# Routing and gather of an expert-choice layer: a copy of x with its interleaved columns apart, two experts gathered in front, fewer routing operations

## The chip, the cores and the metric

The kernel runs on one core of a Trainium2 chip, as one launch. The metric is device microseconds of that core. The kernel before took 2193.86 us as the median of three runs (2193.86, 2193.86 and 2196.22).

## The reference

Two models of two layers each run one after the other on 256 tokens of width 1024, all in f32. The first model (differential attention, a gated delta rule, an MLP) is not touched by the change. A layer of the second is

```python
xn = rms_norm_2(h, attn_norm[l])
... # three kinds of attention on xn @ w_in[l], each normalised, then joined to o
h = h + o @ w_out[l]
h = h + expert_choice_ffn(rms_norm_2(h, ffn_norm[l]), w_router[l], w_gate[l], w_up[l], w_down[l])
```

and its second part is the subject here:

```python
def expert_choice_ffn(xn, w_router, w_gate, w_up, w_down):
    cap = EC_CAPACITY * S // N_EXPERTS                      # 2 * 256 // 16 = 32
    aff = softmax(xn @ w_router)                            # 256 tokens x 16 experts
    g, idx = top_k(aff transposed, cap)                     # each expert takes its 32 best tokens
    xs = xn[idx]                                            # 16 x 32 x 1024
    hid = silu(xs @ w_gate) * (xs @ w_up)                   # every expert has its own 1024x1024 weights
    y = (hid @ w_down) * g
    return zeros.at[idx].add(y)                             # tokens that no expert took stay zero
```

## The kernel before

**Weights.** The three matrices of an expert are 4 MB each, so one layer's experts are 201 MB. They come in blocks of 2 MB, which the SyncE queue (SP) issues one after the other in the order of a list made at build time. A block goes into a slot of a ring of five or, in the first experts, into memory that has no other use any more ("spots": `late`, `combine`, `more`, `dispatch`, `outputs`, `rest`, `hT`). `first_blocks` (L426) lists these first blocks; an entry is kind of weights, expert, part and spot. Ahead of a block SP waits until its place is free: for a spot that is an event of the attention (L3013 and after), for a slot it is `let_go`, the matmul that read the block before. A block that waits holds up all that stand behind it.

**Routing.** `z_route` on TensorE multiplies the transposed, not yet normalised x (`hT`) with the router's weights; the scores stand in two PSUM banks, one per tile of 128 tokens. VectorE (L2321 and after) takes each token's maximum off; ScalarE takes the exponential, scaled with `rstd`, the factor of the norm; VectorE sums and divides. TensorE transposes the 16 scores of each token to 16 rows of 256, and there VectorE finds 32 maxima by four rounds of `max` (8 at a time) and `match_replace`, which writes -1 in their place. What is below zero is chosen. This flag goes back through a transpose (`sel`); a triangular matmul counts how many tokens were chosen ahead of each (`slot`). Comparing the count with 0 to 31 gives `Pm`, a matrix of tokens by (expert, place) with `rstd` where an expert takes a token and zero elsewhere.

**Gather.** `gather` on TensorE multiplies x with `Pm`: x is the stationary operand, in groups of 128 of its columns, and the result are the gathered tokens, transposed, as the experts need them. The columns of a group lie four apart: group c is `x4[:, t, c // 4, :, c % 4]`, so that the weights can be loaded in pieces that are contiguous in memory. `Pm0` and `xs0` are experts 0 to 3, `Pm` and `xs1` the other twelve; these are gathered by `rest()`, which runs after the third expert's gate and up. VectorE and ScalarE scale half of the results each with the norm's gain on the way out of PSUM.

**Experts.** In `experts` TensorE runs over steps s: `gate_up(s)`, the weighted sum back into tokens (`scatter`) of expert s - 2, `down(s - 1)` and `hidden(s)`. After the last expert VectorE adds the sums to x (`x_out`, four operations of 128x512).

**Spares.** `SPARE` (L239) names places where TensorE works off matmuls with the identity (256 columns, results not used) ahead of a wait, and how many in layer 0 and 1: two behind the scores (`aff`), six ahead of the chosen tokens' transposes (`chosen`), one ahead of the gather (`Pm0`).

The order on each engine is the order in which its function is written; the engines wait for one another by semaphores (`P`, `V`, `A` are those of TensorE, VectorE and ScalarE).

## Time and profile before

| | us |
|---|---|
| median of three runs | 2193.86 |
| the profiled execution | 2191.11 |
| its span, from first to last instruction | 2189.7 |
| TensorE busy | 1883.1 (86%) |
| VectorE busy | 912.5 (42%) |
| ScalarE busy | 634.5 (29%) |
| mean of the DMA over the span | 282 GB/s |

A busy share is a mean over very different stretches: two layers of the first model, then twice an attention followed by 16 experts. The page's slices (a fortieth of the span, 54.7 us) tell them apart. The expert layers are the two stretches where the DMA's row stays near 427 GB/s. TensorE's weight loads are shown apart from its matmuls, and overlap them.

### The profile page before, as it was taken

Reading aid. Unit: us, or ns where it says so; the run is one execution under the profiler, and the core shown is the slowest. Engines: PE = TensorE matmul, PEld = TensorE weight load, DVE = VectorE, ACT = ScalarE, POOL = GpSimd, SP = SyncE. Lnnn points to the kernel's source line nnn. Section 1 sums busy time; section 2 is a strip of 40 time slices with the busy share of each in tenths; the row PEclk is TensorE's granted clock in tenths of the full one; section 3 lists DMA queues with packets and bytes.
Section 4 is the critical chain, followed back from the end, with each engine's and each line's share of the span. In section 5 each row is a group of like instructions: output and inputs, shape, how many; then the busy total and the mean of one; then the engine's idle time right before and its main releaser. Section 6 shows DMA issues by size and latency. Waiting matters only on the chain.

```text
span 2189.7 us, 31044 instructions
## 1 busy us (share of the span) xinstructions
PE 1883.1 (86%) x12852; PEld 1254.5 (57%) x12852; DVE 912.5 (42%) x1536; ACT 634.5 (29%) x1098; POOL 43.2 (2%) x46
## 2 busy tenths in 40 slices
PE   6999999999999999999899766666798997666666
PEld 3887888987888889988655322112275652212212
DVE  3675576645576676646753100000068520000001
ACT  3244235535245235534441100000055310000001
POOL 0001000000002000000000000000000000000000
PEclk9999999999999999999999988788899998878788
DMA  9565348556533354554558999999983789999997
GB/s 335 217 231 193 117 154 309 192 192 233 190 138 133 120 187 156 193 192 82 220 215 350 429 426 427 427 426 428 419 270 120 307 366 425 428 426 426 427 427 325
DMA packets 119750, 617.50 MB, mean 282 GB/s; under 512 B 18448, under 2 KB 21434, under 8 KB 86586
## 3 DMA queue, kind: packets, MB, share of 16 engines
q1 hardware_dynamic: 119034, 613.85, 70.8%
q8 instruction: 103, 1.69, 0.3%
q10 hardware_dynamic: 576, 1.66, 0.2%
q14 instruction: 37, 0.30, 0.0%
HBM read 614.44 MB, written 1.05 MB: 281 GB/s over the span
## 4 chain that ended last, share of the span: by engine, by line
PE 60%; DMA 27%; DVE 8%; ACT 2%; issue 1%; SPq 0%; POOL 0%; DVEq 0%; ACTq 0%
PE pb L706 57%; DMA ring<-in_w_up_dram 18%; DMA ar<-in_w_up_dram 4%; DMA hT<-in_w_up_dram 3%; PE pb L709 2%; DVE ar L1640 2%; DVE ar L1648 2%; DMA ring<-in_w_down_dram 1%; DMA ring<-in_ada_w_dram 1%; DVE small L1656 1%; DVE ar L1644 1%; DVE ar L1652 1%; ACT ar L2442 1%; DVE small L1644 0%; ACT hp L2442 0%
## 5 line engine op out<-in xcount | busy, mean ns | idle before, releaser
L706 PE MATMUL pb<-ring,ar 128*32 128x512 f32 (+2 forms) x2144 | 407.0, 734 | 179.9 <-DMA ring<-in_w_up_dram 101.6
L706 PE MATMUL pb<-ar 64*64 64x64 f32 (+10 forms) x3752 | 460.9, 371 | 75.7 <-DMA ring<-in_w_up_dram 69.2
L2446 ACT COPY ar<-pb 128x512 f32<-128x512 f32 (+2 forms) x195 | 112.8, 579 | 916.5 <-PE pb L706 865.4
L1652 DVE COPY ar<-pb 128x512 f32<-128x512 f32 (+5 forms) x98 | 58.7, 599 | 734.2 <-PE pb L706 721.3
L706 PEld LDWEIGHTS pb<-ar 64*64 64x64 f32 (+5 forms) x3752 | 214.7, 144 | 241.7 <-issue 224.2
L706 PEld LDWEIGHTS pb<-ring,ar 128*32 128x32 f32 (+1 forms) x2144 | 105.5, 133 | 394.9 <-issue 385.7
L706 PE MATMUL pb<-hT,ring 128*128 128x256 f32 x1024 | 235.4, 386 | 0.4 <-ACT ar L2442 0.4
L706 PEld LDWEIGHTS pb<-hT,ring 128*128 128x128 f32 x1024 | 193.0, 192 | 33.6 <-issue 7.8
L1640 DVE TENSOR_TENSOR ws<-ring,ws 128x1024 fp32r<-128x1024 f32 x128 | 156.9, 1226 | 123.9 <-ACT ws L2446 122.1
L706 PE MATMUL pb<-hs,ws 128*128 128x256 f32 x1536 | 186.0, 283 | 3.7 <-ACT aux L2446 1.5
L706 PEld LDWEIGHTS pb<-hs,ws 128*128 128x128 f32 x1536 | 184.7, 192 | 5.6 <-ACT aux L2446 1.7
L706 PE MATMUL pb<-ws,h1s 128*128 128x512 f32 x768 | 175.8, 390 | 0.0
L2446 ACT CAST ws<-ring 128x1024 fp32r<-128x1024 f32 x128 | 134.2, 1048 | 127.3 <-PE pb L706 123.4
L706 PEld LDWEIGHTS pb<-ws,h1s 128*128 128x128 f32 x768 | 144.0, 188 | 30.8 <-issue 1.0
L706 PE MATMUL pb<-wp,hp 128*128 128x512 f32 (+1 forms) x636 | 140.0, 378 | 3.5 <-DVE wp L1640 1.6
L706 PEld LDWEIGHTS pb<-wp,hp 128*128 128x128 f32 x636 | 113.6, 188 | 28.6 <-DVE wp L1640 4.4
L709 PEld LDWEIGHTS pb<-c,ar 128*128 128x128 f32 (+3 forms) x620 | 73.3, 155 | 66.6 <-issue 39.2
L709 PE MATMUL pb<-c,ar 128*128 128x128 f32 (+3 forms) x620 | 92.9, 285 | 21.3 <-DMA c<-in_c_dram 9.2
L1640 DVE TENSOR_TENSOR wp<-ring,wp 128x1024 fp32r<-128x1024 f32 (+1 forms) x53 | 61.2, 1155 | 54.7 <-ACT wp L2446 53.2
L1648 DVE SCALAR_TENSOR_TENSOR ar<-ar,pb 128x256 f32<-128x256 f32 (+1 forms) x84 | 40.7, 485 | 66.4 <-ACT ar L2442 59.3
L2446 ACT CAST wp<-ring 128x1024 fp32r<-128x1024 f32 (+1 forms) x53 | 52.5, 991 | 53.8 <-PE pb L706 52.5
L706 PE MATMUL pb<-ring,hT 128*128 128x512 f32 x128 | 58.5, 600 | 0.3 <-DVE ar L1648 0.3
(168 smaller groups left out, 1648.0 us busy)
## 6 DMA issues: line engine op xcount, KB each, us to landing
ring<-in_w_down_dram SPq DMA_DIRECT2D x46, 2048.0 KB, 28.2
ring<-in_w_gate_dram SPq DMA_DIRECT2D x42, 2048.0 KB, 28.6
ring<-in_w_up_dram SPq DMA_DIRECT2D x42, 2048.0 KB, 23.4
ring<-in_w_mlp_dram SPq DMA_DIRECT2D x32, 2048.0 KB, 7.8
ring<-in_w_in_dram SPq DMA_DIRECT2D x27, 2048.0 KB, 9.2
ring<-in_ada_w_dram SPq DMA_DIRECT2D x24, 2048.0 KB, 7.9
ar<-in_w_gate_dram SPq DMA_DIRECT2D x12, 2048.0 KB, 27.8
ar<-in_w_up_dram SPq DMA_DIRECT2D x12, 2048.0 KB, 23.9
```

Of the source, the lines that this page charges most:

```text
L706: return e.matmul(o, l, r, start=start, stop=stop)
L709: return e.transpose(o, i, ident[0:i.shape[0], 0:i.shape[0]])
L1640: return e.tensor_tensor(o, i0, i1, op)
L1644: return e.tensor_scalar(o, i, s1, s2, op0, op1)
L1648: return e.scalar_tensor_tensor(out=o, in0=i0, scalar=s, in1=i1, op0=op0, op1=op1)
L1652: return e.tensor_copy(o, i)
L1656: return e.tensor_reduce(o, i, AX.X, op)
L2442: return e.activation(o, i, fn, scale=scale, **kw)
L2446: return e.copy(o, i)
```

## The change

It has five parts.

1. ScalarE writes a copy of x, `xG`, in four operations (`x_apart`), in which the 128 columns of a group lie side by side. Three of them are queued ahead of the exponentials, one behind. The gather takes its stationary operand from this copy. `x_out` adds the experts' sums to the copy and writes x. The memory of x itself so becomes half of spot `hT`, whose block now also waits for the fourth copy operation.
2. The gather ahead of the first expert covers experts 0 and 1 alone. `second()` gathers experts 2 and 3, behind the first expert's gate and up.
3. Routing operations are merged: the maximum goes into the exponential as a bias, the exponential also makes the sum, the comparison with zero is made on the transposed flags, the counts are compared with 1 to 32, and each step that makes `Pm` takes both tiles of tokens at once.
4. Seven spares instead of six at `chosen`, three instead of one at `Pm0`.
5. The block of spot `rest` is issued ahead of that of `more`, and waits for the last scores of the attention (`s2`, 15) instead of the eighth of its products with v (`pv2`, 7).

```diff
-    two["iota"] = np.broadcast_to(np.arange(32), (128, 32))
+    two["iota"] = np.broadcast_to(np.arange(1, 33), (128, 32))
...
-    ("aff",): (2, 2), ("chosen",): (6, 6), ("Pm0",): (1, 1),
+    ("aff",): (2, 2), ("chosen",): (7, 7), ("Pm0",): (3, 3),
...
-                     more=[ar[:, 18432:22528]], hT=[ar[:, 22528:24576], hT[:, :]],
+                     more=[ar[:, 18432:22528]], hT=[hT[:, :], x[:, :]],
...
+        xG = v4(zone(22528, 2048), 2, 2, 4)
...
                 e.wait_ge(*V("Pm0", l))
+                e.wait_ge(*A("x_apart", l, 3))
 
                 def gather(c, e0, n, pb, o):
                     for t in range(2):
-                        m = mm(pb[:, o:o + 32 * n], x4[:, t, c // 4, :, c % 4],
+                        m = mm(pb[:, o:o + 32 * n], xG[:, t, c // 4, c % 4, :],
                                Pm[:, t, e0:e0 + n].rearrange("p e s -> p (e s)"), t == 0, t == 1)
                     return m
                 for h in range(2):
                     k, pb = bank("xs0", l, h)
                     for c in range(4 * h, 4 * h + 4):
-                        m = gather(c, 0, 4, pb, 128 * (c % 4))
+                        m = gather(c, 0, 2, pb, 64 * (c % 4))
...
+                def second():
+                    e.wait_ge(*V("Pm", l))
+                    k, pb = bank("xs_b", l)
+                    for c in range(8):
+                        m = gather(c, 2, 2, pb, 64 * c)
+                    m.then_inc(*P.up("xs_b", l))
...
+                    if x_ == 2:
+                        e.wait_ge(*V("xs_b", l))
...
                         gate_up(s)
+                    if s == 0:
+                        second()
...
-                        tt(xs_, xs_, pb[:, :], ALU.add).then_inc(*V.up("x", site, l, n))
+                        apart = xG[:, t, h].rearrange("p c q -> p q c")
+                        tt(v4(xs_, 128), apart, v4(pb[:, :], 128), ALU.add).then_inc(*V.up("x", site, l, n))
...
-                for t in range(2):
-                    m = ts(aff[:, t, :], ps("router", l, t)[:, 0:16], mx[:, t:t + 1], None, ALU.subtract)
-                    m.then_inc(*(V.up("logits", l) if t else step()))
+                stt(mx, mx, -1.0, rstd[:, :], ALU.mult, ALU.mult).then_inc(*V.up("logits", l))
                 e.wait_ge(*A("aff_e", l, 1))
-                reduce(smv, aff, ALU.add).then_inc(*step())
...
-                ts(rt1_, rt0, 0.0, None, ALU.is_lt).then_inc(*V.up("chosen", l))
                 e.wait_ge(*P("sel", l))
-                copy(sel, v4(ps("sel", l)[:, 0:32], 2)).then_inc(*V.up("sel", l))
+                ts(sel, v4(ps("sel", l)[:, 0:32], 2), 0.0, None, ALU.is_lt).then_inc(*V.up("sel", l))
...
-                ts(pm, pm, -1.0, None, ALU.add).then_inc(*step())
...
+                def selecting(e0, n, name):
+                    P4 = Pm[:, :, e0:e0 + n]
+                    tt(P4, bc(K2("iota").unsqueeze(1).unsqueeze(1), [128, 2, n, 32]),
+                       bc(pm3[:, :, e0:e0 + n].unsqueeze(3), [128, 2, n, 32]), ALU.is_equal).then_inc(*step())
+                    tt(P4, P4, bc(rstd[:, :].unsqueeze(2).unsqueeze(2), [128, 2, n, 32]), ALU.mult).then_inc(*V.up(name, l))
...
+            def x_apart(l, n):
+                t, h = n // 2, n % 2
+                act(xG[:, t, h], x4[:, t, h].rearrange("p q c -> p c q"), ACT.Copy).then_inc(*A.up("x_apart", l, n))
+
             def experts(l):
+                e.wait_ge(*P("stat", l, 7))
+                for n in range(3):
+                    e.wait_ge(*V("x", "out2", l, n))
+                    x_apart(l, n)
                 e.wait_ge(*V("logits", l))
                 for t in range(2):
-                    act(aff[:, t, :], aff[:, t, :], ACT.Exp, scale=rstd[:, t:t + 1]).then_inc(*A.up("aff_e", l, t))
...
+                    act(aff[:, t, :], ps("router", l, t)[:, 0:16], ACT.Exp, bias=S("r_mx", 2)[:, t:t + 1], scale=rstd[:, t:t + 1],
+                        accum=S("r_sm", 2)[:, t:t + 1]).then_inc(*A.up("aff_e", l, t))
+
+                e.wait_ge(*V("x", "out2", l, 3))
+                x_apart(l, 3)
...
+                    elif spot == "rest":
+                        e.wait_ge(*P("s2", l, 15))
...
                     elif spot == "hT":
                         e.wait_ge(*P("router", l))
+                        e.wait_ge(*A("x_apart", l, 3))
```

The instructions of VectorE in the first layer's routing, before, from the last round of the search for the maxima to the first two experts' weights (`ar` is the working memory, `pb` a PSUM bank, `small` small results; x2 stands for two of a kind in a row):

```order
L2341 MATCH_REPLACE ar<-ar 16x256
L1644 TENSOR_SCALAR ar<-ar 16x256
L1652 COPY ar<-pb 128x32
L1640 TENSOR_TENSOR small<-pb,ar 128x32
L1644 TENSOR_SCALAR small<-small 128x32
L1640 TENSOR_TENSOR ar<-ar,small 128x128 x2
L1644 TENSOR_SCALAR ar<-ar,rstd 128x128 x2
L1640 TENSOR_TENSOR ar<-ar,small 128x384 x2
L1644 TENSOR_SCALAR ar<-ar,rstd 128x384 x2
L1644 TENSOR_SCALAR ar<-pb,small 128x128 x4
```

And the same place on VectorE in the changed kernel, whose line numbers are some 13 higher:

```order
L2352 MATCH_REPLACE ar<-ar 16x256
L1657 TENSOR_SCALAR ar<-pb 128x32
L1653 TENSOR_TENSOR small<-pb,ar 128x32
L1653 TENSOR_TENSOR ar<-ar,small 128x2x64
L1653 TENSOR_TENSOR ar<-ar,rstd 128x2x64
L1653 TENSOR_TENSOR ar<-pb,small 128x4x64
L1653 TENSOR_TENSOR ar<-ar,small 128x2x448
L1653 TENSOR_TENSOR ar<-ar,rstd 128x2x448
L1653 TENSOR_TENSOR ar<-pb,small 128x8x64
```

The comparison with zero has moved into the place of the copy, and between the slots (`small<-pb,ar`) and the matrix of the experts gathered first stand two operations where five stood. The scaling of the first gathered half now comes ahead of the other experts' matrix.

TensorE before, from the spares at `chosen` through the gather to the second expert's gate and up (`c` holds the identity, `ring` the weights):

```order
L706 MATMUL pb<-c 128x256 x6
L709 MATMUL pb<-c,ar 128x16 x2
L706 MATMUL pb<-ar 128x16
L706 MATMUL pb<-ar,c 128x16
L706 MATMUL pb<-ar 128x16
L706 MATMUL pb<-c 128x256
L706 MATMUL pb<-ar,x 128x128 x16
L706 MATMUL pb<-ring,ar 32x512 x18
```

The same on TensorE in the changed kernel, down to the gather of experts 2 and 3:

```order
L707 MATMUL pb<-c 128x256 x7
L710 MATMUL pb<-c,ar 128x16 x2
L707 MATMUL pb<-ar 128x16
L707 MATMUL pb<-ar,c 128x16
L707 MATMUL pb<-ar 128x16
L707 MATMUL pb<-c 128x256 x3
L707 MATMUL pb<-ar 128x64 x16
L707 MATMUL pb<-ring,ar 32x512 x18
...
L707 MATMUL pb<-ar 128x64 x16
L710 MATMUL pb<-c,ar 128x128 x4
L707 MATMUL pb<-ar 32x512 x30
```

The gather no longer reads x, its 16 matmuls have 64 columns, and 16 more stand behind the first expert's gate and up, ahead of the transposes of its hidden values (`128x128 x4`).

ScalarE in the changed kernel around the exponentials (`128x16 x2`):

```order
L2454 ACTIVATE hT<-pb,small 128x256 x2
L2454 ACTIVATE ar<-x 128x512 x3
L2454 ACTIVATE ar,small<-pb,small,rstd 128x16 x2
L2454 ACTIVATE ar<-x 128x512
L2454 ACTIVATE ar<-pb,small 128x64 x4
```

The four rows with `ar<-x` and the `small` that the exponentials write are new.

## Rows read from the trace of the kernel before

**Rows 1.** The page's slices: what the DMA engines moved, GB/s in 40 slices.

```profile
GB/s 335 217 231 193 117 154 309 192 192 233 190 138 133 120 187 156 193 192 82 220 215 350 429 426 427 427 426 428 419 270 120 307 366 425 428 426 426 427 427 325
```

**Rows 2.** Windows: us, busy PE, PEld, DVE, ACT, POOL, granted clock, DMA share, GB/s.

```profile
1165.00:1170.00 5.00, 5.00 (x45) 2.08 (x48) 0.00 (x0) 1.47 (x4) 0.00 (x0) 1.00 0.00 0
1170.00:1175.00 5.00, 4.29 (x40) 1.50 (x36) 0.15 (x1) 0.97 (x2) 0.00 (x0) 1.00 0.91 315
```

**Rows 3.** The chain of waits, first layer: start, us, what.

```profile
1158.21 14.78 PE pb L706 x96
...
1218.73 13.37 DMA ring<-in_w_up_dram
```

**Rows 4.** The timeline of the first layer's routing and gather.

```profile
1147.85 0.51 DVE L1644 TENSOR_SCALAR ar<-pb,small 128x16 f32<-128x16 f32 x2
1148.39 0.65 ACT L2442 ACTIVATE ar<-ar,rstd 128x16 f32<-128x16 f32 x2 [2.60 <-DVE ar L1644]
...
1150.13 4.01 PE L706 MATMUL pb<-c 128*128 128x256 f32 x12
...
1154.66 0.28 DVE L1644 TENSOR_SCALAR ar<-ar 16x256 f32<-16x256 f32 x1
...
1156.26 0.68 PE L706 MATMUL pb<-c 128*128 128x256 f32 x2
...
1156.67 0.18 DVE L1644 TENSOR_SCALAR small<-small 128x32 f32<-128x32 f32 x1
1156.89 0.62 DVE L1640 TENSOR_TENSOR ar<-ar,small 128x128 f32<-128x128 f32 x2
1157.54 0.61 DVE L1644 TENSOR_SCALAR ar<-ar,rstd 128x128 f32<-128x128 f32 x2
...
1158.21 7.74 PE L706 MATMUL pb<-ar,x 128*128 128x128 f32 x32 [1.27 <-DVE ar L1644]
...
1165.87 4.06 PE L706 MATMUL pb<-ring,ar 128*32 128x512 f32 x34
```

**Rows 5.** The timeline of the same places in the second layer.

```profile
1738.14 5.25 PE L706 MATMUL pb<-c 128*128 128x256 f32 x12
...
1742.66 0.28 DVE L1644 TENSOR_SCALAR ar<-ar 16x256 f32<-16x256 f32 x1
...
1746.53 7.73 PE L706 MATMUL pb<-ar,x 128*128 128x128 f32 x32 [1.27 <-DVE ar L1644]
...
1754.19 4.06 PE L706 MATMUL pb<-ring,ar 128*32 128x512 f32 x34
```

**Rows 6.** The timeline of ScalarE, first layer, ahead of the exponentials.

```profile
1134.24 0.63 ACT L2442 ACTIVATE ar<-x 128x512 f32<-128x512 f32 x1 [6.29 <-DVE x L1648]
1134.77 0.19 ACT L2442 ACTIVATION_READ_ACCUMULATOR ar<-x 128x1 f32 x1
...
1144.81 0.98 ACT L2442 ACTIVATE hT<-pb,small 128x256 f32<-128x256 f32 x2 [1.22 <-PE pb L709]
```

**Rows 7.** The timeline of TensorE: router, transposes of x, later gather of twelve.

```profile
1141.88 1.85 PE L706 MATMUL pb<-wrt,hT 128*128 128x16 f32 x16
...
1143.59 1.19 PE L709 MATMUL pb<-c,x 128*128 128x128 f32 x8
...
1196.47 10.59 PE L706 MATMUL pb<-ar,x 128*128 128x384 f32 x32
```

**Rows 8.** Windows of 1 us within the first layer's gather.

```profile
1161.00:1162.00 1.00, 1.00 (x6) 1.00 (x6) 0.00 (x0) 0.00 (x0) 0.00 (x0) 0.50 0.58 238
...
1164.00:1165.00 1.00, 1.00 (x6) 1.00 (x6) 0.00 (x0) 0.00 (x0) 0.00 (x0) 1.00 0.00 0
```

**Rows 9.** The timeline of SP's queue: first and last of 11 issues.

```profile
1169.57 0.33 SPq L3035 DMA_DIRECT2D ring<-in_w_gate_dram  x1
...
1196.02 0.33 SPq L3035 DMA_DIRECT2D ar<-in_w_gate_dram  x1
```

**Rows 10.** The timeline of VectorE: first of the last layer's four additions.

```profile
2179.73 0.69 DVE L1640 TENSOR_TENSOR x<-x,pb 128x512 f32<-128x512 f32 x1 [1.22 <-PE pb L706]
```

More of the change, by code:

```diff
@@ L89 @@
     "group": "stat g_sum xg",
-    "route": "router logits aff_e aff affT chosen sel slot Pm0 Pm xn xs0 xs1 PA PW",
+    "route": "router logits aff_e aff affT chosen sel slot Pm0 Pm xn xs0 xs_b xs1 PA PW x_apart",
     "norm": "root normed",
@@ L424, in program @@
         blocks, order = {}, []
-        first_blocks = (("gu", 0, 0, None), ("gu", 0, 1, None), ("gu", 0, 2, None), ("gu", 2, 1, "late"), ("gu", 1, 0, "combine"), ("gu", 1, 1, "more"),
-                        ("gu", 1, 2, "dispatch"), ("gu", 0, 3, "outputs"), ("gu", 1, 3, "rest"), ("down", 0, 0, None), ("down", 0, 1, None),
+        first_blocks = (("gu", 0, 0, None), ("gu", 0, 1, None), ("gu", 0, 2, None), ("gu", 2, 1, "late"), ("gu", 1, 0, "combine"), ("gu", 1, 3, "rest"), ("gu", 1, 1, "more"),
+                        ("gu", 1, 2, "dispatch"), ("gu", 0, 3, "outputs"), ("down", 0, 0, None), ("down", 0, 1, None),
                         ("gu", 2, 0, "hT"))
@@ L1492, in z_route @@
                     for t in range(2):
-                        psum.until(psum.at["router", l, t], V, "logits", l)
+                        psum.until(psum.at["router", l, t], A, "aff_e", l, t)
             def experts(l):
@@ L2348, in experts, with gathered @@
                 tt(pm3, v4(ps("slot", l)[:, 0:32], 2), sel, ALU.mult).then_inc(*V.up("slot", l))
[L2349 to L2359 removed]
+                def selecting(e0, n, name):
[3 more added lines that the diff above has]
+                    tt(P4, P4, bc(rstd[:, :].unsqueeze(2).unsqueeze(2), [128, 2, n, 32]), ALU.mult).then_inc(*V.up(name, l))
+                def gathered(to, c0, nc, src):
+                    shape = [128, nc, to.shape[2]]
+                    return tt(to[:, c0:c0 + nc, :], v4(src, nc), bc(fncol[l][:, c0:c0 + nc].unsqueeze(2), shape), ALU.mult)
+                selecting(0, 2, "Pm0")
                 e.wait_ge(*P("xs0", l, 0))
[L2361 to L2363 removed]
+                gathered(xs0[:, :, 0:64], 0, 4, ps("xs0", l, 0)[:, 0:256]).then_inc(*V.up("xs0", l, 0))
+                selecting(2, 14, "Pm")
+                e.wait_ge(*P("xs_b", l))
+                gathered(xs0[:, :, 64:128], 0, 8, ps("xs_b", l)[:, :]).then_inc(*V.up("xs_b", l))
                 def rest():
```

29 lines of the change are left out of this document (9 added, 20 removed).

## The prediction

> **What bounds the kernel now.** I read the page's slices first, and of them the row of what the DMA engines moved [rows 1]. From about slice 22 on the kernel is in its expert layers, and nearly every slice moves 426 to 428 GB/s, whatever PE does beside it: the stream of expert weights sets the time there. A block of 2 MB (2,097,152 bytes) at 427 GB/s takes 4.91 us. One hole per layer belongs to this change, just ahead of the plateau, and the windows show the first: from 1165 to 1170 us PE is busy all the time and the DMA moves nothing; from 1170 to 1175 it moves 315 GB/s, which is 3.7 us at the full rate, so it comes back at about 1171.3 [rows 2]. All places for blocks are full then, and the first comes free when the first expert's matmuls have read it. The chain of waits says what the hole hangs on: one unbroken piece of PE of 14.78 us from 1158.21, and from 1218.73 pieces of DMA [rows 3]. So the end of a layer moves with the moment at which the first expert's gate and up matmuls start. I call it the start: 1165.87 in the first layer, 1754.19 in the second [rows 4, 5]. Ahead of it stands a chain of small operations, which the timeline gives one by one [rows 4]. In these rows one f32 matmul stands as two, and I count rows.
>
> **The change part by part.**
>
> *Routing up to the selection.* Two subtractions (0.51) go, and one operation on 128x2 comes; the nearest row is 0.18 for 128x32, so 0.33 is saved. The two exponentials (0.65) gain a read of the accumulator each: in the rows of ACT such a read of 0.19 begins 0.54 after the start of an operation of 0.63, so it adds 0.10 to 0.19 [rows 6]. Two cost 0.20 to 0.38; I take 0.30. The sum on DVE behind them (0.18 and a step of 0.03) goes. Together 0.24 earlier. The comparison on 16x256 (0.28 and 0.03) leaves the chain too, since it moves into the place of a copy behind the transposes. So these could start 0.55 earlier [rows 4].
>
> *Seven spares for six.* A spare is a matmul with an identity that PE works off while it waits; the transposes stand behind them in its queue. At the full clock a row takes 0.33 for 384 columns (10.59 for 32) and so 0.22 for the 256 of a spare [rows 7]. Six spares (12 rows) take 4.01 in the first layer, 5.25 in the second. First layer: fourteen rows, starting 0.24 earlier, are issued by 1149.89 + 4.01 + 0.44 = 1154.34; the selection's transposes came at about 1154.99 and would now at 1154.44: no cost. Second: the twelve bind already, since the comparison ends at 1742.94 and the spares at 1743.39 [rows 5]. Two rows more cost 0.44 at the full clock, 0.9 at half; less the 0.24 of the earlier start, 0.2 to 0.6 later. I take 0.25.
>
> *Behind the slots.* The operation at 1156.67 goes, and two pairs on 128x128 (0.62 and 0.61) become two operations of half the total size. From 1156.67 to the gather at 1158.21 is 1.54; two operations of 0.31 with their steps make about 0.70: 0.84 saved. But three spares instead of one stand ahead of the gather: six rows at 0.22 are 1.3, from 1156.26 less 0.55, and end at 1157.0, 0.2 behind the operands. So the gather starts 1.2 earlier. In the second layer the same steps give 0.25 - 0.84 + 0.2: 0.4 earlier [rows 4, 5].
>
> *The gather.* Now its 32 rows with 128 moving columns take 7.66 to the start (0.24 each) in either layer. Moving does not bind them: 128 columns need 0.11 at the rate above. PE's clock does not either: six rows fall in the microsecond at granted clock 0.5, and six in the one at 1.0 [rows 8]. What is left is the fetch of the stationary operand, which is x with a step of four elements. The nearest row with a contiguous one of that size is the router: 16 rows in 1.85, 0.116 each [rows 7]. With the copy apart, and 64 moving columns, I take 0.116 for all 32: 3.75 instead of 7.66, 3.9 saved per layer. Bounds: 0.116 and 0.24.
>
> *Experts 2 and 3.* Their 32 rows, 3.7 us, move behind the first expert's gate and up, in front of all that releases later blocks. The stock of blocks hides them: the queue issues 11 from 1169.57 to 1196.02 and then none until 1218.73 [rows 3, 9]. These carry 11 x 4.91 = 54.0 us, from 1171.3 to 1225.3; the next, with the 1.7 from issue to traffic of the first, would flow from 1220.4. The slack is 4.9, and 3.7 fits: no cost. Without that cover it is 3.7 per layer. The selection of the other 14 experts on DVE runs beside the matmuls of the first.
>
> *The copy.* Four ACT operations on 128x512; the nearest row is 0.63. Three stand ahead of the exponentials. ACT's last work before them ends at 1145.79 [rows 6]; with steps 3 x 0.66 ends at 1147.8, and the exponentials are ready at 1148.06: hidden by 0.3. The fourth stands behind them and ends near 1149.7, well before the gather; the block that takes x's place waits for it, some 12 us before the hole.
>
> *The last addition of a layer* reads the copy with a step of 512 bytes: four operations of 0.69 on the path [rows 10]. I take no cost; bounds are nothing and twice the time, 2.8 per layer.
>
> The Trainium skill (Advanced Engine Details and Errata, SBUF Cachelines) has lines of 16 bytes in SBUF, and a penalty for an access that meets another line each time. That speaks for the gather's gain and against the copy and the addition, which read so after the change; the sum by it is the first rival's. The trace agrees for PE's gather in part: eight transposes with the same strided x take 1.19, or 0.15 each against 0.24 [rows 7].
>
> *The block of place "rest"* is issued ahead of another and at an earlier event. All places are full before the hole in either order, so the queue only empties sooner: nothing.
>
> **Sum.** First layer 1.2 + 3.9 = 5.1, second 0.4 + 3.9 = 4.3, together 9.4. The profiled execution took 2191.11 (span 2189.7), so 2181.7 on its basis; it lies 2.75 below the median of the runs, 2193.86, and from that I get 2184.5.
>
> **The rivals.**
>
> *Strided reads slow ACT and DVE too.* With a fixed part of about 0.2 as in the small operations, at twice the time per element a copy takes 1.06; three end at 1149.05, 1.0 after the exponentials are ready; four additions take 2.0 more, less idle time between them some 1.6. Per layer 2.6, in all 5.2: 2189.7. At twice the whole durations it is 2192. For it: the gather's pace, 1.8 ns per stationary element. Against: the transposes fetch 128 elements in 0.15 at most, 1.2 ns each, which is no more than ACT and DVE take now (0.63 and 0.69 for 512).
>
> *The lower clock.* The first half of the gather in the first layer ran at 0.5. There a contiguous fetch may take 2 x 0.116; if half of the rows meet it, 1.9 per layer is lost: 2188.3; if all, 3.7: 2191.9. Against: PE had stood idle between slots and gather, and the new spares fill that.
>
> *Slower: the second gather runs the stock dry.* If the step is not the cause and a row keeps 0.24, the first gather gains nothing and the second takes 7.7, 2.8 more than the slack of 4.9. The place is the issue at 1218.73, and it decides from 4.9 / 32 = 0.153 per row. Per layer 2.8 lost against 1.2 and 0.4 gained: 2193.86 + 4.0 = 2197.9. For it: the transposes, faster with the same step. Against: moving, clock and a wait are excluded, and the router's fetch of the same size takes half.
>
> **How the numbers follow.** My forecast 0.62; the lower clock 0.13, mostly the milder form; strided reads 0.15; dry stock 0.07; 0.03 for others. My case alone lies between 2182 and 2187. The range goes from 2181.5 to 2191.0: it takes in the milder clock and the strided reads by element, and leaves out the dry stock, the low clock throughout and whole doubling. Below 0.2% (4.4 us) a measurement can't tell this kernel from no change. Faster by more: my case, the milder clock and a third of the strided case, 0.74; within: the rest of these, 0.18; slower 0.08.
>
> **What would show it.** In the profile after: 32 rows with 64 columns ahead of the start in some 3.7 us, starts near 1160.8 and 1749.9, the hole's end as much sooner; exponentials at about 1148.1 (after 1148.4 the copies are not hidden); the four additions at 0.69; the gap in the issues ending about 1217 and no drop of the GB/s behind it. A start that is earlier with a layer's end unmoved would make the argument from the DMA wrong; a gather at 0.2 or more per row, that of the fetch.

## The result: 0.15% faster, a third of what was forecast

The changed kernel takes 2190.66 us (median of 20 runs) against 2194.14 for the kernel before (20 runs): a ratio of 0.9985, with a 95% interval of 0.9979 to 0.9991. So it gains 3.3 us by the ratio (the two medians lie 3.5 apart), where 9.4 were forecast. The time lies inside the range, the gain does not come near the forecast's.

The spans of the two profiled executions (2191.4 now, 2189.7 before) don't show this: the one of the changed kernel reached the router of the first expert layer 3.25 us later, and that distance arose in the first 130 us of the program, which the change does not touch. So I compare stretches that begin at the router's second half.

The timeline of the changed kernel, the same places as [rows 4], with the ScalarE rows between:

```profile
1148.64 1.96 PE L707 MATMUL pb<-wrt,hT 128*128 128x16 f32 x16 [0.18 <-DVE hT L1657]
...
1149.15 3.53 ACT L2454 ACTIVATE ar<-x 128x512 f32<-128x512 f32 x3
...
1151.11 0.16 DVE L1661 SCALAR_TENSOR_TENSOR small<-small,rstd 128x2 f32<-128x2 f32 x1
1152.77 0.36 ACT L2454 ACTIVATE ar<-pb,small,rstd 128x16 f32<-128x16 f32 x1
...
1153.74 0.17 DVE L1673 RECIPROCAL small<-small 128x2 f32<-128x2 f32 x1 [2.48 <-ACT ar L2454]
1153.80 1.11 ACT L2454 ACTIVATE ar<-x 128x512 f32<-128x512 f32 x1
...
1154.58 5.64 PE L707 MATMUL pb<-c 128*128 128x256 f32 x14
...
1158.68 0.40 DVE L2352 MATCH_REPLACE8 ar<-ar 16x256 f32<-16x256 f32 x1
1160.16 0.29 PE L710 MATMUL pb<-c,ar 16*128 16x16 f32 x2
...
1161.42 1.54 PE L707 MATMUL pb<-c 128*128 128x256 f32 x6
...
1162.80 3.68 PE L707 MATMUL pb<-ar 128*128 128x64 f32 x32
...
1166.41 4.06 PE L707 MATMUL pb<-ring,ar 128*32 128x512 f32 x34
```

Read it from the bottom. The gather takes 3.61 us to the start instead of 7.66, as forecast. But above it there are two waits that were not there before. The three copies of x take 3.53 instead of 2.0, a single one 1.11 instead of 0.63, and the first exponential starts 1.50 us after its operand (1151.27). And the search for the maxima ends at 1159.08, while the transposes of the selection start at 1160.16, where the fourteen rows of spares (5.64 us) end.

The second layer, against [rows 5], reads the same way:

```profile
1735.98 3.54 ACT L2454 ACTIVATE ar<-x 128x512 f32<-128x512 f32 x3
...
1741.43 5.76 PE L707 MATMUL pb<-c 128*128 128x256 f32 x14
...
1745.52 0.40 DVE L2352 MATCH_REPLACE8 ar<-ar 16x256 f32<-16x256 f32 x1
...
1747.12 0.29 PE L710 MATMUL pb<-c,ar 16*128 16x16 f32 x2
...
1749.77 3.68 PE L707 MATMUL pb<-ar 128*128 128x64 f32 x32
...
1753.38 4.06 PE L707 MATMUL pb<-ring,ar 128*32 128x512 f32 x34
```

The last additions, against [rows 10]: four in 4.48 us with the steps between them, a single one 1.04 instead of 0.69. Before they took 3.26 from the first's start to the last's end (2179.73 to 2182.99).

```profile
2180.17 4.48 DVE L1653 TENSOR_TENSOR x<-ar,pb 128x512 f32<-128x512 f32 x4 [1.22 <-PE pb L707]
```

Behind the start, the chain of issues on SP is as forecast (against [rows 9] and the second of [rows 3]): the gap in the issues ends 55.5 us behind the start, 2.7 later than before, and the window across it loses nothing.

```profile
1170.11 0.33 SPq L3062 DMA_DIRECT2D ring<-in_w_gate_dram  x1
...
1199.33 0.33 SPq L3062 DMA_DIRECT2D ar<-in_w_gate_dram  x1
1221.94 0.33 SPq L3062 DMA_DIRECT2D ring<-in_w_up_dram  x1
```

```profile
1220.00:1225.00 5.00, 5.00 (x52) 1.41 (x44) 0.00 (x0) 0.00 (x0) 0.00 (x0) 1.00 1.00 423
1225.00:1230.00 5.00, 5.00 (x24) 1.85 (x24) 0.00 (x0) 0.58 (x1) 0.00 (x0) 1.00 1.01 429
```

The ledger, in us (negative is earlier than before), from the router's second half in each layer:

| step | forecast, layer 1 | measured | forecast, layer 2 | measured |
|---|---|---|---|---|
| router to reciprocal (exponentials) | -0.24 | +1.20 | -0.24 | +1.22 |
| reciprocal to the selection's transposes | -0.31 | +0.72 | +0.49 | +0.52 |
| from there to the gather | -0.65 | -0.58 | -0.65 | -0.56 |
| gather to the start | -3.9 | -4.05 | -3.9 | -4.05 |
| the four last additions | 0 | +1.22 | 0 | +1.22 |
| sum | -5.1 | -1.49 | -4.3 | -1.65 |

The measured sums are -3.1 together, and the runs say -3.3. (The 1.22 is read from the last layer; the first layer's four take 4.51, from 3.26.)

The ledger leaves out the stretch from the start to the first of the last additions. In the two profiled executions the changed kernel takes longer there, 424.83 and 426.79 us in the two layers against 424.37 and 425.54, so that from the router's second half to the end of the program these two lie only 1.55 apart. Over the traces of the experiments below this turns out to be scatter: five kernels that gather nothing behind the first expert's gate and up take 424.75 and 425.33 on average, seven that do take 424.57 and 425.51, and the single traces of either kind reach from 424.3 to 425.1 in the first layer and from 424.8 to 426.8 in the second. (The natural order and the spares as before are left out, since their first expert met the lower clock.) So the second gather is hidden, and the ledger's -3.1 stands.

### The profile page after: what moved, and what is told of

The parts are those of the page before. It is cut to its first block, busy times and chain, and to the rows that moved or that the text cites. A ratio compares the mean times of both kernels' runs of the same rounds, so it can differ in the third digit from the quotient of the medians.

```text
span 2191.4 us, 31202 instructions
## 1 busy us (share of the span) xinstructions
PE 1884.7 (86%) x12928; PEld 1249.3 (57%) x12928; DVE 912.6 (42%) x1516; ACT 643.1 (29%) x1110; POOL 43.2 (2%) x46
## 4 chain that ended last, share of the span: by engine, by line
PE 59%; DMA 27%; DVE 9%; ACT 3%; issue 1%; SPq 0%; POOL 0%; DVEq 0%; ACTq 0%
PE pb L707 57%; DMA ring<-in_w_up_dram 17%; DMA ar<-in_w_up_dram 4%; DMA x<-in_w_up_dram 3%; PE pb L710 3%; DVE ar L1653 2%; DVE ar L1661 2%; DMA ring<-in_w_down_dram 1%; DMA ring<-in_ada_w_dram 1%; DVE small L1669 1%; ACT ar L2454 1%; DVE ar L1657 1%; DVE ar L1665 1%; DVE x L1653 1%; DVE small L1657 0%
## 5 line engine op out<-in xcount | busy, mean ns | idle before, releaser
L707 PE MATMUL pb<-ar 64*64 64x64 f32 (+11 forms) x3744 | 429.5, 347 | 38.5 <-DMA ring<-in_w_up_dram 31.0
L1665 DVE COPY ar<-pb 128x512 f32<-128x512 f32 (+3 forms) x96 | 58.3, 608 | 727.7 <-PE pb L707 716.2
L707 PEld LDWEIGHTS pb<-ar 64*64 64x64 f32 (+5 forms) x3744 | 228.5, 147 | 188.6 <-issue 164.0
L707 PE MATMUL pb<-wp,hp 128*128 128x512 f32 (+1 forms) x636 | 140.2, 379 | 3.5 <-DVE wp L1653 1.6
L707 PE MATMUL pb<-hT,ar 128*32 128x512 f32 x200 | 67.0, 804 | 32.6 <-DMA ring<-in_w_up_dram 32.6
```

The lines of the kernel that those rows point to most:

```text
L707: return e.matmul(o, l, r, start=start, stop=stop)
L1665: return e.tensor_copy(o, i)
```

## The experiments

The theory after this reading: the change earns what was forecast in the gather and behind the slots, and gives 6.3 us back in three places: the copies (2.9), the additions (2.4) and the spares (1.0). The first two are of one kind, an access with a step from element to element on ScalarE and VectorE. The rivals: that gains at the start do not reach a layer's end at all; that the spares are the cause; that the second gather costs. All ratios are to the kernel before, measured beside each set; the change itself has 0.9985. A difference of ratios is given in us of 2194.

| kernel | ratio | 95% interval |
|---|---|---|
| the change | 0.9985 | 0.9979 to 0.9991 |
| copies behind the exponentials | 0.9967 | 0.9954 to 0.9979 |
| five spares at the selection | 0.9997 | 0.9988 to 1.0007 |
| copy in natural order | 1.0053 | 1.0039 to 1.0066 |
| four experts in front | 0.9987 | 0.9978 to 0.9996 |
| x put back | 0.9972 | 0.9962 to 0.9983 |
| block "rest" as before | 0.9989 | 0.9980 to 0.9998 |
| copies behind and x put back | 0.9961 | 0.9948 to 0.9973 |
| spares as before | 1.0029 | 1.0018 to 1.0041 |
| strided writes | 0.9984 | 0.9975 to 0.9993 |
| kernel before with the new spares | 0.9997 | 0.9988 to 1.0006 |
| both cures, four experts in front | 0.9953 | 0.9941 to 0.9966 |
| kernel before with merged routing | 0.9988 | 0.9979 to 0.9997 |

**Copies behind the exponentials.**

```diff
-                for n in range(3):
-                    e.wait_ge(*V("x", "out2", l, n))
-                    x_apart(l, n)
                 e.wait_ge(*V("logits", l))
...
-                e.wait_ge(*V("x", "out2", l, 3))
-                x_apart(l, 3)
+                for n in range(4):
+                    e.wait_ge(*V("x", "out2", l, n))
+                    x_apart(l, n)
```

> The changed kernel with all four copies of x queued behind the exponentials instead of three ahead of them. In the changed kernel's trace the three take 3.53 us (1.11 each and steps), and the first exponential starts at 1152.77, 1.50 us after its operands (1151.27). Theory (the copies' strided read costs double per element and delays the scores): the exponentials start right behind the operand on 128x2, the stretch from the router's second half to the start of the first expert falls from 17.8 to about 16.3 in both layers, and the time by 2 x 1.5 = 3.0 from 2190.7 to about 2187.7; the copies, now 4.7 us behind the exponentials, end before the gather and cost nothing. Rival (what is saved ahead of the start does not reach a layer's end, since the stock of blocks or the issues hold it back): the same shift of the start, but 2190.7 as before.

The ratio is 0.9967, 2185.99 us. Its timeline: the exponential starts 0.03 us after its operand (1150.83), and the four copies (4.74) run beside the search.

```profile
1150.67 0.16 DVE L1661 SCALAR_TENSOR_TENSOR small<-small,rstd 128x2 f32<-128x2 f32 x1
1150.86 0.36 ACT L2454 ACTIVATE ar<-pb,small,rstd 128x16 f32<-128x16 f32 x1 [2.25 <-DVE small L1661]
...
1151.92 4.74 ACT L2454 ACTIVATE ar<-x 128x512 f32<-128x512 f32 x4
...
1152.67 5.83 PE L707 MATMUL pb<-c 128*128 128x256 f32 x14
...
1164.68 4.06 PE L707 MATMUL pb<-ring,ar 128*32 128x512 f32 x34
```

From the router's second half to the start it takes 16.5 us in the first layer (17.8 in the change), as expected, and 15.1 in the second (17.9), more than expected: there the spares met the full clock, and 14 rows took 3.19. The ratio fell by 0.0018, or 3.9 us, with 3.0 expected. The two intervals meet only at their ends. That rules out the rival: what is saved ahead of the start does reach the end of a layer.

**x put back into its order.**

```diff
-                        apart = xG[:, t, h].rearrange("p c q -> p q c")
-                        tt(v4(xs_, 128), apart, v4(pb[:, :], 128), ALU.add).then_inc(*V.up("x", site, l, n))
+                        tt(xs_, xn[:, 512 * n:512 * n + 512], pb[:, :], ALU.add).then_inc(*V.up("x", site, l, n))
...
+                    if 5 <= s <= 8:
+                        n = s - 5
+                        e.wait_ge(*P("gu", l, 2, 1))
+                        together = xG[:, n // 2, n % 2].rearrange("p c q -> p q c")
+                        copy(v4(xn[:, 512 * n:512 * n + 512], 128), together).then_inc(*step())
```

> The changed kernel with x put back into its order while the experts run: VectorE copies the interleaved copy into a buffer that is free by then, in four operations beside the experts 5 to 8, and the last additions of each layer read that buffer contiguously. Theory (a step of 512 bytes makes each addition 1.11 instead of 0.69, and both layers' ends wait for them): additions of 0.69 again, the four in 3.3 instead of 4.5 us, 2 x 1.25 = 2.5 saved: 2190.7 becomes about 2188.2. Rival (only the last layer's additions end the program; those of the first layer are covered by the next layer's first weights): 1.25 saved, 2189.4. Second rival (the additions were long because they wait on the sums, not for the step): still 1.1 each, 2190.7.

```profile
2174.11 0.69 DVE L1653 TENSOR_TENSOR x<-xn,pb 128x512 f32<-128x512 f32 x1 [1.22 <-PE pb L707]
...
2176.69 0.69 DVE L1653 TENSOR_TENSOR x<-xn,pb 128x512 f32<-128x512 f32 x1 [0.17 <-PE pb L707]
```

The additions take 0.69 again (1.04 in the change) and the four 3.27. The ratio is 0.9972; 0.0013 less than the change is 2.8 us, with 2.5 expected. The two intervals overlap, so this ratio alone does not tell 2.5 from the rival's 1.25. The traces do: from the end of the first layer's additions to the router's second half in the second layer it takes 139.7 us in the change and 140.2 here (139.9 before), although these additions took 4.51 in one and 3.27 in the other. So what the first layer's additions cost is not covered by anything behind them, and both layers' count.

The copies that put x back show something else: each reads the same copy with the same step of 512 bytes, on the same engine, and takes 0.67 to 0.68.

```profile
1284.95 0.68 DVE L1665 COPY xn<-ar 128x512 f32<-128x512 f32 x1
```

So on VectorE the time with this step is 0.67 for a copy and 1.04 for an addition with a second operand from PSUM: the price belongs to the operation as much as to the step. (What VectorE takes for a contiguous copy of this size from SBUF to SBUF was not run.)

**Both cures together** (the two edits above).

> The changed kernel with both cures together: all copies behind the exponentials (alone 2186.0 against 2190.7) and x put back into its order beside the experts. Theory (the two prices are independent, one ahead of the start and one at a layer's end): 2186.0 - 2.5 = 2183.5, about 0.5% below the kernel before. Rival (one of the two is already covered once the other is gone): 2185 to 2186.

0.9961, 8.6 us below the kernel before; the interval (5.9 to 11.4 us) holds the forecast's 9.4. In the first layer the stretch to the start is 15.1 instead of 20.5 us before, in the second 16.5 instead of 20.8; the additions cost what they did. So 5.4 and 4.3 are saved, against the 5.1 and 4.3 of the prediction. The two prices account for most of what the prediction had left out. The third, the spares, is not cured here but depends on the clock: in this trace the first layer's fourteen rows met the upper level and took 3.19, those of the second took 5.86, and the stretches from the reciprocal to the selection lie 1.45 us apart (5.18 and 6.63).

**The copy in natural order**: the copies read and write contiguously, the gather reads the copy with x's step, the additions read it contiguously.

```diff
-        xG = v4(zone(22528, 2048), 2, 2, 4)
+        xN = zone(22528, 2048)
+        xG = v4(xN, 2, 2, 128)
...
-                        m = mm(pb[:, o:o + 32 * n], xG[:, t, c // 4, c % 4, :],
+                        m = mm(pb[:, o:o + 32 * n], xG[:, t, c // 4, :, c % 4],
...
-                act(xG[:, t, h], x4[:, t, h].rearrange("p q c -> p c q"), ACT.Copy).then_inc(*A.up("x_apart", l, n))
+                act(xN[:, 512 * n:512 * n + 512], x[:, 512 * n:512 * n + 512], ACT.Copy).then_inc(*A.up("x_apart", l, n))
...
+                        tt(xs_, xN[:, 512 * n:512 * n + 512], pb[:, :], ALU.add).then_inc(*V.up("x", site, l, n))
```

> The changed kernel with the copy of x kept in the order of x: the four ScalarE copies read and write contiguous columns, the gather takes its stationary operand from the copy with a step of four elements (as the kernel before from x), and the last additions read the copy contiguously. Theory (a step of 16 bytes or more costs time on each engine that reads so): copies of 0.63 that end ahead of the exponentials, additions of 0.69; but the gather keeps 0.23 per row even with 64 moving columns, so 7.6 us instead of 3.7 ahead of the start, and as much again behind the first expert, beyond the slack of the stock of blocks. Per layer +3.9 -1.5 -1.25, and up to +2.6 for the stock: 2 x (1.2 to 3.8), so 2193 to 2198. Rival (the gather's pace came from its 128 moving columns, or from x itself): 0.12 per row, and 2190.7 - 2 x 2.75 = 2185.2. Second rival (the copies were long for another reason than the step, such as their place beside TensorE's fetches): they stay at 1.1.

```profile
1147.28 2.08 ACT L2454 ACTIVATE ar<-x 128x512 f32<-128x512 f32 x3
...
1159.64 7.52 PE L708 MATMUL pb<-ar 128*128 128x64 f32 x32
...
1167.09 5.58 PE L708 MATMUL pb<-ring,ar 128*32 128x512 f32 x34
```

```profile
1160.00:1165.00 5.00, 5.00 (x23) 5.00 (x22) 1.52 (x3) 0.00 (x0) 0.00 (x0) 0.84 0.00 0
1165.00:1170.00 5.00, 5.00 (x26) 2.76 (x29) 1.09 (x1) 1.26 (x4) 0.00 (x0) 0.50 0.00 0
```

This run isolates the step. Same tile, same engine, same place: a copy takes 0.63 when it reads contiguously and 1.11 with a step of four (three in a row 2.08 and 3.53). And the gather with 64 moving columns is as slow as with 128 (7.45 to the start), so the fetch of the stationary operand sets its pace, not the columns and not x's place in memory. The clock does not either: it fell from 1.00 to 0.50 within this gather, and the pace stayed. The time came out worse than expected (1.0053, 2204.62 us). The stock of blocks ran dry sooner than I had placed it: the fourth block behind the start goes out at

```profile
1175.75 0.33 SPq L3062 DMA_DIRECT2D ring<-in_w_down_dram  x1
1189.37 0.33 SPq L3062 DMA_DIRECT2D ar<-in_w_down_dram  x1
```

22.3 us behind the start (12.2 in the kernel before), and the DMA falls to 334 to 338 GB/s from 1185 to 1195:

```profile
1180.00:1185.00 5.00, 5.00 (x27) 4.01 (x29) 1.04 (x2) 0.38 (x1) 0.00 (x0) 0.54 0.99 423
1185.00:1190.00 5.00, 5.00 (x44) 1.30 (x40) 0.49 (x2) 0.00 (x0) 0.00 (x0) 0.77 0.78 334
1190.00:1195.00 5.00, 5.00 (x52) 1.42 (x48) 0.00 (x0) 0.59 (x1) 0.00 (x0) 1.00 0.96 338
```

The stock of three blocks there (14.7 us) is a nearer limit than the eleven at 1218.73. The lower clock has a part in it, as the first expert's gate and up took 5.58 and 6.65 us in the two layers instead of 4.06; the run does not tell the two apart. In the change the fourth block goes out 14.9 us behind the start, and the windows from 1175 to 1195 move 419 to 436 GB/s: its own 3.6 us fit.

This fall of the clock also stands beside what the runs on the spares say below: seven and three spares were in place, and TensorE is shown busy without a gap from 1158 on, in the strided gather, before the grant fell between 1163 and 1164.

**Strided writes**: the copies and additions with their elements in the other order, so that the read is contiguous and the write has the step.

```diff
-                act(xG[:, t, h], x4[:, t, h].rearrange("p q c -> p c q"), ACT.Copy).then_inc(*A.up("x_apart", l, n))
+                act(xG[:, t, h].rearrange("p c q -> p q c"), x4[:, t, h], ACT.Copy).then_inc(*A.up("x_apart", l, n))
...
-                        tt(v4(xs_, 128), apart, v4(pb[:, :], 128), ALU.add).then_inc(*V.up("x", site, l, n))
+                        tt(v4(xs_, 128).rearrange("p q c -> p c q"), xG[:, t, h], v4(pb[:, :], 128).rearrange("p q c -> p c q"), ALU.add).then_inc(*V.up("x", site, l, n))
```

> The changed kernel with the same copies and additions in the other order of elements: each copy reads x contiguously and writes with a step of 512 bytes, and each last addition reads the copy contiguously, the sums in PSUM with a step of 16 bytes, and writes x with a step of 16 bytes. Theory (what costs is a strided read of SBUF, a strided write is free): copies of 0.63 to 0.70, hidden ahead of the exponentials, 2 x 1.5 = 3.0 saved; of the additions none or all of their 2 x 1.25, by whether the strided read of PSUM costs as one of SBUF does. Ratio to the kernel before 0.9960 to 0.9972 (the change had 0.9985). Rival (any strided access costs, or the operation with three dimensions does): both stay at 1.11, 0.9985.

```profile
1150.69 3.45 ACT L2453 ACTIVATE ar<-x 128x512 f32<-128x512 f32 x3
...
2179.81 4.66 DVE L1653 TENSOR_TENSOR x<-ar,pb 128x512 f32<-128x512 f32 x4 [1.55 <-PE pb L707]
```

The theory fell for ScalarE: a write with a step of 512 bytes costs ScalarE as much as a read with one of 16 (3.45 against 3.53 for three, 1.09 against 1.11 for one). VectorE's additions take 1.08 (1.04 in the change), but the run does not tell a strided write from a strided read of PSUM, as both are in it. Since a copy between the two orders has the step on one of its sides, only moving it off the path helps.

**Five spares at the selection** (`("chosen",): (5, 5)`).

> The changed kernel with five spares at the selection instead of seven (the three ahead of the gather stay). In the changed kernel's trace 14 rows of spares take 5.64 and 5.76 us at the lower clock and the transposes of the selection come at 1160.15, 1.07 us behind the end of the search for the maxima (1159.08). Theory (the spares bind): ten rows take at most 4.3 us and end ahead of the search, the transposes come 1.0 to 1.1 us sooner in each layer, 2190.7 becomes about 2188.5, the gather stays at 3.7 us. Rival (the spares are needed for the clock): fewer of them let the grant fall in the gather, which then takes 5 to 7 us, and the time stays or rises to 2191 to 2195.

```profile
1154.66 3.56 PE L707 MATMUL pb<-c 128*128 128x256 f32 x10
...
1160.47 2.83 PE L707 MATMUL pb<-c 128*128 128x256 f32 x6
1163.10 4.11 PE L707 MATMUL pb<-ar 128*128 128x64 f32 x32
```

```profile
1161.00:1162.00 1.00, 1.00 (x4) 0.82 (x3) 0.47 (x2) 0.00 (x0) 0.00 (x0) 0.50 0.74 311
```

The wait at the selection was gone (the transposes at 1159.21, right behind the search), but the six rows of spares ahead of the gather, which take 1.54 in the change, took 2.83 at the lower clock of 1.2 GHz (granted 0.50). The start came 0.64 and 0.53 later than in the change, counted from the router's second half. The ratio is 0.9997, 2.6 us worse, though the two intervals overlap. The rival was right in the time and in that the grant fell, not in the place: the gather took 4.03 and 3.81 to the start, not 5 to 7, and the spares ahead of it bore the lower clock.

**Spares as before** (`("chosen",): (6, 6), ("Pm0",): (1, 1)`).

> The changed kernel with the spares of the kernel before: six at the selection and one ahead of the gather, all else as changed. Five and three gave a gap on TensorE of 1.0 us ahead of the selection's transposes, after which the three spares took 2.83 instead of 1.54 at the lower clock; the time was 2193.3. Theory (the spares are worth their wait, since they keep the clock up for the gather and for the spares ahead of it): the selection comes 0.6 to 0.9 sooner, but the gather runs in part at the lower clock, at 0.2 per row there, so 3.7 becomes 4.5 to 6: 2191 to 2194. Rival (they only stand in the way): 2 x 0.8 saved, 2189.

```profile
1159.70 6.28 PE L707 MATMUL pb<-ar 128*128 128x64 f32 x32 [0.40 <-DVE ar L1653]
...
1165.91 6.50 PE L707 MATMUL pb<-ring,ar 128*32 128x512 f32 x34
...
1172.06 0.33 SPq L3062 DMA_DIRECT2D ring<-in_w_gate_dram  x1
```

```profile
1160.00:1165.00 5.00, 5.00 (x29) 5.00 (x27) 2.33 (x3) 0.00 (x0) 0.00 (x0) 0.56 0.00 0
1165.00:1170.00 5.00, 5.00 (x25) 1.78 (x28) 0.28 (x1) 1.25 (x4) 0.00 (x0) 0.50 0.00 0
```

1.0029, 9.7 us slower than the change and slower than the kernel before, past the range that I expected. The lower clock covers the gather (6.2 to the start) and, which I had not foreseen, the first expert's gate and up: 6.50 instead of 4.06, so that the first block is released 6.15 us behind the start instead of 3.70. In the kernel before a low stretch lay within the slow gather, where the pace was the same at either level [rows 8].

**The kernel before with the new spares** (seven and three, nothing else).

> The kernel before with the spares of the change alone: seven at the selection, three ahead of the gather. Theory (the spares earn only where the gather is short: here the strided fetch keeps TensorE occupied for 7.7 us and the clock is up again when the experts start): the gather 0.23 per row and the first expert's gate and up 4.06 as before, a wait of 0 to 0.5 at the selection: ratio 0.9995 to 1.0005. Rival (the spares by themselves are what made the change faster): 0.998 to 0.999.

```profile
1159.49 7.73 PE L706 MATMUL pb<-ar,x 128*128 128x128 f32 x32 [0.40 <-DVE ar L1644]
...
1167.16 4.06 PE L706 MATMUL pb<-ring,ar 128*32 128x512 f32 x34
```

0.9997 (0.9988 to 1.0006): no change. With the run above this says what the spares are: worth nothing by themselves, and 9.7 us once the gather is short. With five and three the first expert's gate and up had stayed at 4.06 in both layers, which points to the two more ahead of the gather, not to the one at the selection; they were not run alone.

**Four experts in front**, from the contiguous copy, without `second()`.

```diff
-                        m = gather(c, 0, 2, pb, 64 * (c % 4))
+                        m = gather(c, 0, 4, pb, 128 * (c % 4))
...
-                    if s == 0:
-                        second()
...
-                selecting(0, 2, "Pm0")
+                selecting(0, 4, "Pm0")
```

> The changed kernel with four experts gathered ahead of the first expert again, in one go with 128 moving columns, from the contiguous copy; nothing is gathered between the first expert's gate and up and its hidden values. Theory (the fetch of the stationary operand sets the pace, and the second gather is hidden by the stock of blocks): 32 rows still take 3.7 to 4.0 us; two operations on twice the columns add 0.6 in the chain, so the start comes 0.6 to 0.9 later per layer: 2192 to 2192.5. Rival (moving 128 columns costs its own time): 7 us, and 2190.7 + 2 x 4 = 2198. Second rival (the second gather of 3.7 us is not hidden): 2190.7 - 2 x 3 = 2185.

```profile
1163.47 3.82 PE L707 MATMUL pb<-ar 128*128 128x128 f32 x32
```

The gather with 128 columns takes 3.82 against 3.68, and the ratio is 0.9987: no difference that can be told. The start, expected 0.6 to 0.9 later, came 0.9 earlier in both layers of this trace. The fourteen rows at the selection took only 4.50 and 4.78 there, and the two larger operations (0.42 and 0.43 instead of 0.29 each) are hidden behind the three spares ahead of the gather: from the selection's transposes to the gather it takes 2.64 in either kernel. So no gain of the split into two and two shows once the fetch is contiguous. **With both cures** it is

> Copies behind the exponentials and x put back (together 0.9961 of the kernel before), and four experts gathered in front with nothing between gate and up and the hidden values. Theory (the split is worth only the two shorter operations ahead of the gather, 0.3 in all, and the second gather is hidden): 0.9961 to 0.9966. Rival (the second gather, 3.7 us, delays later releases and so the layer): 0.994 to 0.995. Second rival (with no more gap to fill the clock falls in the longer chain, as with fewer spares): 0.998 and the first expert's gate and up above 5 us.

0.9953 (0.9941 to 0.9966), the lowest ratio of all, though its interval overlaps that of the two cures alone. The start comes 15.4 and 16.8 us behind the router's second half, so the split is not needed; whether the difference to 0.9961 is more than scatter stays open. The first expert's gate and up stayed at 4.06 in both layers, but the clock did not hold throughout. In the second layer it fell to 0.50 in the gather, which took 5.25 to the start instead of 3.74, so there the second rival came true in part, with seven and three spares in place:

```profile
1742.36 5.32 PE L707 MATMUL pb<-ar 128*128 128x128 f32 x32
```

Against the change, this version beats it clear of both intervals.

**Block "rest" as before** (order of the list and event).

> The changed kernel with the block of spot rest issued in its former place and at its former event. Theory (the places are full before the hole in either order): no change, 2190.7 within 1, and the first block after the start of the experts still goes out 3.7 us behind the start. Rival (the earlier block is worth something, since it lets those behind it go out in time): 2 to 4 slower, 2193 to 2195. Other rival (it takes bandwidth from the weights that the attention's output matmuls wait for): 1 to 2 faster.

0.9989: nothing that can be told, and the first release still comes 3.70 behind the start.

**The kernel before with the merged routing alone.** All of the third part of the change with the old gather, spares and order of blocks, and without the copy.

> The kernel before with the merged routing operations alone: the maximum as the exponential's bias with the sum in the same operation, the comparison behind the transposes, counts from 1, both tiles of tokens in one operation. Gather from x with its step, four experts in front, old spares, old order of blocks. Theory (these steps are worth what the rows say: 0.24 and 0.31 up to the selection, 0.5 behind the slots): the stretch from the router's second half to the start falls from 20.5 and 20.8 to 19.4 and 20.0, the gather keeps 0.23 per row: ratio 0.9990 to 0.9993. Rival (the spares at the selection take all of the first two): 19.9 and 20.3, ratio 0.9995 or none that can be told. Second rival (with the accumulator's reads the exponentials cost more than the operations that they replace): slower, 1.0005.

```profile
1154.12 2.76 PE L707 MATMUL pb<-c 128*128 128x256 f32 x12
...
1161.25 7.74 PE L707 MATMUL pb<-ar,x 128*128 128x128 f32 x32 [0.68 <-DVE ar L1641]
```

The stretch to the start is 19.1 and 20.1 us, from 20.5 and 20.8: 1.4 and 0.7 saved, 1.1 and 0.8 expected. The ratio of 0.9988 (2.6 us, interval 0.7 to 4.6) agrees. In the first layer the full clock (12 rows in 2.76) kept the spares out of the way.

## Why the prediction was wrong, step by step

- **The bound, and that the start carries the end: right.** The copies behind the exponentials moved the start and the time with it.
- **The gather: right.** 3.61 us to the start, 3.75 forecast; 0.113 per row. The run with the natural order shows that the fetch of the stationary operand with a step was the cause.
- **The operations behind the slots: right** (-0.58 and -0.56; -0.65 forecast).
- **"The copy ... hidden by 0.3": wrong, and the first of the failed steps.** I took 0.63, the row of a contiguous copy, for one with a step of 16 bytes. It takes 1.11, so the first exponential starts 1.5 us behind its operand: 1.44 and 1.46 per layer against the forecast, 2.9 in all. The merged exponentials themselves were sized well: from the first one's start to the reciprocal 0.97, against 0.90 before (1148.39 to 1149.29) with one operation less behind them.
- **"The last addition: I take no cost": wrong.** 1.22 per layer, 2.4 in all. The price lay between the bounds (nothing and 2.8) and not far from the 1.6 of the first rival.
- **"Seven spares: no cost" in the first layer: wrong, 1.0 us.** I reckoned with the 4.01 us of [rows 4], part of which ran at the full clock; in the change nearly all fourteen rows ran at the lower one (5.64; granted 0.50 from 1153 to 1159). The second layer's term came out at +0.52 with +0.49 forecast, and that is luck as well: in the traces with seven spares the stretch from the reciprocal to the selection's transposes takes anything from 5.18 to 6.72 us, by the clock that the spares meet. One number for this term was the mistake; it is a range of 1.5 us per layer.
- **Experts 2 and 3 at no cost: right in the time, wrong in the place of the limit.** The stock runs dry first at the fourth block behind the start, not at 1218.73, as the natural order showed with 7.5 us and a slower first expert; 3.6 still fit, and kernels with and without the second gather take the same time from the start to the last additions.
- **Block "rest": right, nothing.**

What happened is mainly the first rival, strided reads on ScalarE and VectorE at about twice the time per element, in its milder form: 2189.7 was its time, a gain of 4.2, and the runs gave 3.3, with the spares' 1.0 on top. That it comes so near is partly luck, as its copies were too cheap (1.0 per layer, 1.5 measured) and its additions too dear (1.6, 1.2 measured). I gave it 0.15. The argument against it was the mistake: I set the price of a strided access on those two engines by TensorE's transposes [rows 7], which read the same x with the same step in 0.15 us each. Neither they nor the gather are rows of those engines, and the prediction has no row of ScalarE or VectorE with a step. As it turned out, the gather's own pace, 0.24 [rows 4] or 1.9 ns per element, was the nearer: the copy's 1.11 for 512, less about 0.2 that is fixed (my estimate, from the small operations' 0.16 to 0.19), is 1.8 ns, and the addition's 1.04 is 1.6. VectorE's copy with the same step, 0.67, is 0.9 by the same estimate. Why it and the transposes take so little stays open; no run here was made on that.

The Trainium skill (Advanced Engine Details and Errata, SBUF Cachelines) has a penalty for an access that meets another line of 16 bytes each time, and the trace agrees for both engines: 1.11 against 0.63 on ScalarE, 1.04 against 0.69 for VectorE's addition. I had weighed it and then set it aside by a row of another operation.

## What to carry to other kernels

Moving a layout change from one engine to another moves its price too: a copy that makes an operand contiguous has the step on one of its own sides, and so has every later reader that needs the old order, so price both at the strided pace and place them where nobody waits. A row bounds a cost only if it is of the same engine, the same operation and the same kind of access: here the same step cost VectorE 0.35 us in an addition (1.04 for 0.69), while its copy took 0.67. And when a slow stretch on TensorE is shortened, look at where the granted clock was low within it: a low stretch that was hidden there can fall on what comes next, as it did here with the old spares. The time of the spares themselves depends on the clock that they meet, so treat it as a range.

## What the runs showed of the hardware

- ScalarE, f32, 128x512: 0.63 us contiguous, 1.11 when it reads with a step of 16 bytes, 1.09 when it writes with one of 512. VectorE's addition of SBUF and PSUM: 0.69 contiguous, 1.04 when it reads SBUF with a step of 512 bytes. VectorE's copy from SBUF to SBUF with the same reading step: 0.67.
- TensorE's fetch of a 128x128 f32 stationary operand: 0.113 us per row contiguous at the full clock, and 0.233 with a step of 16 bytes. The latter is nearly the same for 64 and 128 moving columns (0.233 and 0.239) and at granted clock 0.5 and 1.0 [rows 8]; the contiguous gather is not: 6.2 us to the start, 0.19 per row, where most of it met the lower clock.
- With the short gather and the spares as before, the granted clock was 0.50 in most of the gather and in the first expert's gate and up, in both layers: 6.50 and 6.44 us for 34 rows that take 4.06 at the upper level. Shortly before, in the first layer, TensorE had been busy for 0.71 and 0.60 of two single microseconds (1157 and 1159). With three more matmuls with an identity in front (two rows each), gate and up took 4.06 in every layer with a contiguous gather, though one gather met the lower level (5.25 us). With the strided gather of 64 columns the same spares did not help: the clock fell while TensorE was shown busy without a gap, and gate and up took 5.58 and 6.65.
- Fourteen rows of spares took from 3.19 to 5.95 us in different layers and runs, by the clock they met.
